# Four column groups of w_in as seven block products each, token-major, then turned

**Trace summary.** The page is one execution under the profiler, slowest core; times in us unless marked ns, Lnnn a source line. Parts: engine busy times, 40 slices in busy tenths (PEclk is TensorE's granted clock), DMA queues, the critical chain, the costliest instruction groups (busy, mean ns, idle before and its releaser), DMA issues.

```text
span 1352.2 us, 13880 instructions
## 1 busy us (share of the span) xinstructions
PE 1071.7 (79%) x5984; PEld 500.5 (37%) x5984; DVE 354.4 (26%) x502; ACT 160.5 (12%) x319; POOL 68.0 (5%) x66
## 2 busy tenths in 40 slices
PE   8999999999986886766566666757565656899998
PEld 4458887446432332222222222323232212233333
DVE  1843736853421121221112120000000000111116
ACT  1112216003210110000000000000000000010002
POOL 0112112310000011000000000000000000000000
PEclk9999999998987888888888888878787877899999
DMA  9637333365999999999999999999999999999981
GB/s 352 228 108 266 125 125 125 125 244 234 426 407 429 429 428 432 427 427 428 429 428 432 430 421 428 413 428 427 415 427 413 423 428 411 389 396 383 395 342 62
DMA packets 89470, 476.15 MB, mean 352 GB/s; under 512 B 10096, under 2 KB 10496, under 8 KB 67904
## 3 DMA queue, kind: packets, MB, share of 16 engines
q1 hardware_dynamic: 83312, 471.88, 85.8%
q0 software_dynamic: 560, 2.88, 0.6%
q10 hardware_dynamic: 5536, 0.47, 0.3%
HBM read 473.12 MB, written 2.10 MB: 351 GB/s over the span
## 4 chain that ended last, share of the span: by engine, by line
DMA 50%; PE 46%; SPq 2%; issue 1%; DVE 0%; ACT 0%; DVEq 0%
DMA ring<-in_w 50%; PE ps L1678 8%; PE ps L1791 7%; PE ps L1973 6%; PE ps L2053 4%; PE ps L1645 4%; PE ps L2148 3%; PE ps L1622 2%; PE ps L2108 2%; PE ps L2166 2%; PE ps L1939 2%; SPq L551 1%; PE ps L1932 1%; PE ps L2121 1%; SPq L470 1%
## 5 line engine op out<-in xcount | busy, mean ns | idle before, releaser
L2053 PE MATMUL ps<-ring,area 128*32 128x512 f32 x1024 | 161.3, 783 | 126.8 <-DMA ring<-in_w 126.8
L1973 PE MATMUL ps<-ring,area 128*32 128x512 f32 x976 | 146.9, 721 | 106.5 <-DMA ring<-in_w 106.5
L1398 DVE TENSOR_TENSOR h<-ps,h 128x2048 f32<-128x2048 f32 x32 | 73.3, 2292 | 288.3 <-PE ps L1939 288.2
L2053 PEld LDWEIGHTS ps<-ring,area 128*32 128x32 f32 x1024 | 42.8, 137 | 232.5 <-issue 232.5
L1678 PE MATMUL ps<-hT,ring 128*128 128x256 f32 x512 | 112.9, 380 | 0.0
L1973 PEld LDWEIGHTS ps<-ring,area 128*32 128x32 f32 x976 | 31.6, 123 | 203.7 <-issue 203.4
L1678 PEld LDWEIGHTS ps<-hT,ring 128*128 128x128 f32 x512 | 96.7, 190 | 13.9 <-issue 1.2
L1453 DVE TENSOR_TENSOR hT<-area,ps 128x128 f32<-128x128 f32 x16 | 4.6, 288 | 317.7 <-ACT area L953 317.7
L2017 PE MATMUL ps<-ring,area 128*32 128x512 f32 x496 | 59.1, 618 | 11.0 <-DMA ring<-in_w 11.0
L1932 PE MATMUL ps<-area,hs 128*128 128x128 f32 x512 | 64.3, 279 | 0.6 <-DVE area L1379 0.6
L2108 PE MATMUL ps<-ring,hT 128*32 128x512 f32 x472 | 57.9, 620 | 7.4 <-DMA ring<-in_w 4.5
(11 more groups left out here) (328 smaller groups left out, 1020.8 us busy)
## 6 DMA issues: line engine op xcount, KB each, us to landing
ring<-in_w SPq DMA_DIRECT2D x126, 2048.0 KB, 20.7
ring<-in_w SPq DMA_DIRECT2D x63, 1024.0 KB, 15.1
ring<-in_w SPq DMA_DIRECT2D x14, 4096.0 KB, 25.1
ring<-in_w_in SPq DMA_DIRECT2D x28, 1024.0 KB, 14.2
ring<-in_w_out SPq DMA_DIRECT2D x16, 1024.0 KB, 8.1
ring<-in_w_pg SPq DMA_DIRECT2D x11, 1024.0 KB, 14.1
area<-in_w SPq DMA_DIRECT2D x2, 2048.0 KB, 14.2
hs<-in_w SPq DMA_DIRECT2D x4, 1024.0 KB, 14.4
```

Of the source, the lines that this page charges most:

```text
L1398: dve.tensor_tensor(h[:, t, :], ps[:, bank:bank + 4, :].rearrange("p b n -> p (b n)"), h[:, t, :], ALU.add).then_inc(acc_done, 1)
L1973: ins = mm(ps[SLOTS * g:SLOTS * g + SLOTS, 0, :], XG[:, b, k, SLOTS * e:SLOTS * e + SLOTS], s[:, D_EXP * kk:D_EXP * kk + D_EXP], start=(k ...
L2053: ins = mm(ps[SLOTS * g:SLOTS * g + SLOTS, 0, :], XG[:, b, k, SLOTS * e:SLOTS * e + SLOTS], s[:, D_EXP * kk:D_EXP * kk + D_EXP], start=(k ...
```

**Timings so far.**

- time, median of 3 runs: 1349.91 us (1349.31 to 1349.97)
- profiled execution, time: 1354.05 us
- profiled execution, span: 1352.2 us
- TensorE busy: 1071.7 us, 79%
- VectorE busy: 354.4 us, 26%
- ScalarE busy: 160.5 us, 12%
- GpSimd busy: 68.0 us, 5%
- chain that ended last: DMA 50%, PE 46%

**Computes.**

```
xn = rmsnorm(h, g_mix)
z  = xn @ w_in                       # [256 x 3584]
x_lru, gate_lru, q, k, v = split(z)  # 1024, 1024, 1024, 256, 256 columns
xc = causal_conv(x_lru)              # 4 taps along the tokens
y_lru = rg_lru(xc) * gelu(gate_lru)  # gates from xc, then a scan along the tokens
y_attn = attention(q, k, v)
h = h + [rmsnorm(y_lru); rmsnorm(y_attn)] @ w_out
h = h + hier_moe(rmsnorm(h))         # 32 experts, all of their weights are streamed
h = h + gate(h) * p
```

**Modification.** Groups 0 to 3 are made token-major, as groups 5 and 6 are: tokens as the held operand (128 tokens x 128 of K), 256 columns of weights as the moving one. Each group is seven products of 8 matmuls: blocks of 128 tokens, 1024 of K and 256 columns. Products 0, 3, 5 and 6 accumulate in one PSUM bank (`lru_x`); product 1, and after it 4 and 2 as one sum, stand in the other (`lru_w`). The order is 0, 1, 3, 4, 5, 2, 6, and what a bank holds is read before the next product goes into it; the banks trade places from group to group. ScalarE reads four of them into `ring` with the token's scale (`read_product`), VectorE adds three (`add_lru`), after which eight transposes a group (`turn_blocks`) make the blocks channel-major and ScalarE copies them out in two operations of 512 (`copy_blocks`). VectorE makes four differences of weight blocks a group (128 x 2048 each). The scale row, its two matmuls and GpSimd's 16 scalings go.

Ring slots 0 to 3 hold ScalarE's copies of the token sums and two difference blocks, so groups 0 to 3 load into the other eight slots; a group's loads wait until the group but one before it is done. All 16 blocks are now finished ahead of the gates. VectorE's attention steps are written out between the differences.

```diff
+IN_SLOTS = (0, 1, 2, 3, 4, 5, 10, 11, 8, 9, 6, 7)
+LRU_ORDER = (0, 1, 3, 4, 5, 2, 6)
+def front_slot(c):
+    if c < BLOCKS_FROM:
+        return IN_SLOTS[c]
+    return 4 + (c - BLOCKS_FROM) % 8 if c < WIN_CHUNKS else c % RING
...
             for g, cols in enumerate(WIN_GROUPS):
+                lru = g - 3
+                if lru == 0:
+                    sp_q.wait_ge(made_dve, 7)
+                    sp_q.wait_ge(products_ps, 3)
+                elif lru > 0:
+                    sp_q.wait_ge(products_ps, PRODUCTS * lru)
+                    if lru > 1:
+                        sp_q.wait_ge(block_ps, lru - 1)
...
             for c in range(16):
+                if c < 8:
+                    sp_q.wait_ge(products_ps, PRODUCTS * (LRU_GROUPS + c // 4))
+                    sp_q.wait_ge(block_ps, LRU_GROUPS - 1 + c // 4)
...
-            def scale_block(c):
-                pool.wait_ge(block_copied, c + 1)
-                piece = xl[:, c, 3:3 + T] if c < CB else gt[:, c - CB, :]
-                pool.tensor_tensor(piece, piece, r_row, ALU.mult).then_inc(in_scaled, 1)
...
+            act.activation(ring[:, 0, :], part(0, 2048), ACT.Copy).then_inc(z_act, 1)
+            act.activation(ring[:, 1, :], hs_flat[:, 2048:4096], ACT.Copy).then_inc(z_act, 1)
...
+            def read_product(g, m, t, n):
+                act.wait_ge(products_ps, lru_made(g, m))
+                act.activation(lru_z(g, t, n), lru_w(g) if m == 4 else lru_x(g), ACT.Copy, scale=rstd[:, t:t + 1]
+                               ).then_inc(z_act, 1)
+            def copy_blocks(g):
+                act.wait_ge(block_ps, g + 1)
+                for b in range(2):
+                    act.activation(dst, ps[:, 2 + b, :].rearrange("p (c t) -> p c t", c=2), ACT.Copy).then_inc(block_copied, 1)
...
+            def lru_column(g):
+                dve.tensor_tensor(t_sums[0], lru_block(g, 0, 1), lru_block(g, 0, 0), ALU.subtract).then_inc(lru_sums, 1)
+            def lru_cross(g):
+                dve.tensor_tensor(t_sums[1], lru_block(g, 1, 1), t_sums[0], ALU.subtract).then_inc(lru_sums, 1)
+            def lru_row(g):
+                dve.tensor_tensor(b12, lru_block(g, 1, 1), b12, ALU.subtract).then_inc(lru_sums, 1)
+            def lru_last(g):
+                dve.wait_ge(products_ps, lru_made(g, 1))
+                dve.tensor_tensor(b21, b21, t_sums[1], ALU.subtract).then_inc(lru_sums, 1)
+            def add_lru(g, m, t, n, first_read):
+                dve.wait_ge(products_ps, lru_made(g, m))
+                dve.wait_ge(z_act, S_COPIES + 4 * g + first_read)
+                dve.scalar_tensor_tensor(out=piece, in0=lru_x(g) if m == 5 else lru_w(g), scalar=rstd[:, t:t + 1], in1=piece,
+                                         op0=ALU.mult, op1=ALU.add).then_inc(z_dve, 1)
...
-            def block_of(c):
-                for kq in range(4):
-                    for kk in range(4):
-                        ins = mm(ps[:, c % 2, 0:T], w[:, kk, P * cb:P * cb + P], hT[:, k, :],
-                                 start=(k == 0), stop=(k == KD - 1))
...
+            def lru_product(out_, y, w, opens):
+                for kk in range(8):
+                    ins = mm(out_, y[:, kk, :], w[:, kk, :], start=(opens and kk == 0), stop=(kk == 7),
+                             skip_group_check=not opens)
+                ins.then_inc(products_ps, 1)
...
+            def turn_blocks(g):
+                pe_.wait_ge(z_dve, 3 * g + 3)
+                pe_.wait_ge(z_act, S_COPIES + 4 * g + 4)
+                for cb in range(4):
+                    for t in range(NT):
+                        ins = pe_.transpose(ps[:, 2 + cb // 2, at:at + P],
+                                            lru_z(g, t, cb // 2)[:, P * (cb % 2):P * (cb % 2) + P], ident[:, :])
+                ins.then_inc(block_ps, 1)
...
-            block_of(13)
+            lru_6(3)
+            turn_blocks(3)
 
             pe_.wait_ge(xc_ready, 2)
...
                 ins.then_inc(gates_ps, 1)
-            block_of(14)
-            block_of(15)
```

More of the change, by code:

```diff
@@ L1092, in _, with qk_mean @@
                 ins.then_inc(pieces_added, 1)
-            for t in range(NT):
+            def qk_mean(t):
                 dve.wait_ge(qsq_ready, t + 1)
@@ L1116, in _, with copy_kT @@
                 dve.wait_ge(qk_ready, t + 1)
-            for t in range(NT):
+            def copy_kT(t):
                 dve.wait_ge(kT_ps, t + 1)
@@ L1138, in convolution, with shift @@
                 ins.then_inc(xc_ready, 1)
-            dve.wait_ge(zeroed, 4)
-            for t in range(NT):
+            def shift(t):
+                if t == 0:
+                    dve.wait_ge(zeroed, 4)
                 dve.wait_ge(S_ready, t + 1)
@@ L1148, in _, with denominators @@
                 dve.tensor_tensor(sk, sink_bc[:, :], mx, ALU.subtract).then_inc(shifted, 1)
-                convolution(t)
-            for t in range(NT):
+            def denominators(t):
                 den = stat[:, 3 * t + 2, :]
@@ L1168, in _ @@
                 ins.then_inc(yat_ready, 1)
+            qk_mean(0)
+            add_lru(0, 1, 0, 0, 1)
+            lru_last(0)
+            qk_turned(0)
+            qk_mean(1)
+            add_lru(0, 5, 1, 1, 3)
+            lru_column(1)
+            add_lru(0, 2, 0, 1, 2)
+            qk_turned(1)
+            copy_kT(0)
+            lru_cross(1)
+            lru_row(1)
+            add_lru(1, 1, 0, 0, 1)
+            lru_last(1)
+            convolution(0)
+            copy_kT(1)
+            lru_column(2)
+            add_lru(1, 5, 1, 1, 3)
+            lru_cross(2)
+            add_lru(1, 2, 0, 1, 2)
+            shift(0)
+            lru_row(2)
+            shift(1)
+            add_lru(2, 1, 0, 0, 1)
+            lru_last(2)
+            convolution(1)
+            lru_column(3)
+            copy_PT(0)
+            add_lru(2, 5, 1, 1, 3)
+            lru_cross(3)
+            add_lru(2, 2, 0, 1, 2)
+            denominators(0)
+            attended(0)
+            lru_row(3)
+            denominators(1)
+            copy_PT(1)
+            add_lru(3, 1, 0, 0, 1)
+            lru_last(3)
+            attended(1)
+            add_lru(3, 5, 1, 1, 3)
+            add_lru(3, 2, 0, 1, 2)
             dve.wait_ge(yT_ps, 1)
@@ L1637, in _ @@
             pe_.transpose(ps[:, 1, 0:P], prm[:, :], ident[:, :]).then_inc(prm_ps, 1)
-            pe_.wait_ge(diag_ready, 1)
-            for t in range(NT):
-                ins = mm(ps[:, 0, P * t:P * t + P], ones_row, r_diag[:, t, :], start=True, stop=True)
-            ins.then_inc(prm_ps, 1)
             def in_product(i, y, w):
@@ new lines, in lru_arrived, with lru_0, lru_1 @@
+            def lru_arrived(g, half):
+                first = BLOCKS_FROM + 4 * g + 2 * half
+                chunk(first)
+                chunk(first + 1)
+            def lru_0(g):
+                lru_arrived(g, 0)
+                if g:
+                    pe_.wait_ge(z_dve, 3 * g)
+                lru_product(lru_x(g), x_block(0, 0), lru_block(g, 0, 0), True)
+            def lru_1(g):
+                lru_arrived(g, 1)
+                if g:
+                    pe_.wait_ge(z_act, S_COPIES + 4 * g)
+                lru_product(lru_w(g), x_block(0, 1), lru_block(g, 1, 0), True)
@@ L1734, in values @@
                 pe_.wait_ge(PT_dve, t + 1)
+                pe_.wait_ge(block_copied, 4 + 2 * t)
                 if t:
```

240 lines of the change are left out of this document (152 added, 88 removed).

**Estimate beforehand.** TensorE was taken to bound the front, and its delay to move the whole stream: +4.3 us ahead of the gates, -2.3 behind, +2.2 for the clock, +4.2 in all; 1349.91 goes to 1354.1, range 1349.9 to 1359.5.

**Outcome.** Run time stayed within half a per cent, up by 0.38%.

The changed kernel takes 1354.64 us (median of 20 runs, 1353.78 to 1369.46), the kernel before 1349.97 beside it (20 runs, 1349.31 to 1353.49): a ratio of 1.0038, with a 95% interval of 1.0026 to 1.0051. Slower by 4.7 us. The ratios leave out runs that the chip disturbed, so a ratio isn't always the quotient of the two medians beside it.

The account below looks back on a forecast made before the run.

Parts of the forecast that it names:

- Matmuls: Groups 0 to 3 on TensorE: 224 instead of 256, 32 fewer (-13.8 us), all from behind the gates.
- The scale row: Ahead of the gates: the two matmuls that spread the scale row go, -0.4 us.
- Turning, the wait at the last one, the second copy of k: Ahead of the gates: 32 transposes +3.5 us, last turning waiting for ScalarE's read +0.75, VectorE's late copy +0.5.
- VectorE: Ahead of the gates: 13 new differences at 2.29 us, 12 additions at 0.5; busy 91.5 of some 118 us, fits.
- Behind the gates: Gates to cross(0): TensorE waits 11.5 us for VectorE's first addition; cross(0) comes 2.3 us earlier after the gates.
- The clock: At cross(0), after the idle: lower clock costs 2.2 us, from below 0, from above 3.4.
- Loads: Weight loads of the groups and w_out: cost 0, covered by products; without cover up to 13.5 us a group.
- Rival 1: At cross(0): clock stays up or its loss falls where TensorE waits anyway; +2.0 us, 1351.9; chance 0.17.
- Rival 2: Ahead of the gates: VectorE falls behind, 3 to 8 us come out, 1357 to 1362; chance 0.15.
- rival 3: Behind the gates: the 32 fewer matmuls pass through to the end, -9.5 us, 1340.4; chance 0.05.
- rival 4: VectorE falling behind and a late load add up, above 1362 us; chance 0.03.

Follow-up runs that it names:

- the first experiment: Kernel before with only blocks 14 and 15 and their ScalarE copies moved ahead of the gates; 1365.0 us, ratio 1.0118.
- the second profile: Changed kernel, unchanged, timed and profiled again beside later follow-up runs; 1354.42 us, ratio 1.0024.
- all seven traces with the idle: Profiles with 11 us idle ahead of cross(0): changed kernel's two, its variants without added matmuls in that idle, and kernel before with blocks 14 and 15 ahead of the gates.
- the third lot: Last of three lots of follow-up runs; kernel before there 1350.27 us (23 runs), changed kernel 1354.42 us.
- the pair of traces above: Two profiles of the changed kernel with the last group's two products and turning moved behind the gates; 1343.19 us without clock loss at the logits, 1346.64 with 3.4 lost.
- the filled kernel: Changed kernel with 12 matmuls of no use between opening(0) and cross(0); 1354.76 us, ratio 1.0039, and again 1354.16, ratio 1.0015.

**Why the prediction was right.**

1354.1 was forecast and 1354.64 measured. Step by step, in the profile:

- Matmuls: 32 fewer, all of them behind the gates. Right; the first experiment shows it apart from everything else.
- The scale row: -0.4 forecast. From the last row of 24 records of the start-up to the first of the w_in pass is 10.41 us (31.52 to 41.93), before 10.85 (30.88 to 41.73): -0.44. The start-up itself ended 0.64 later than before's in this execution and 0.63 earlier in the next one, which isn't the change's; with it the gates stand at 209.15 for 208.9 forecast.
- Turning, the wait at the last one, the second copy of k: +3.5, +0.75 and +0.5 forecast. From the start of the w_in pass to the gates is 167.22 us, in both profiles of the changed kernel, before 162.84: +4.38 for 4.75. The last turning waits 0.61. scores(0) waits about 0.3: the product in front (L1817) starts at 129.49 and takes 3.45, VectorE's second copy of k ends at 133.08, the scores start at 133.22. So +3.5 stands, and the two small terms were 0.14 and 0.2 too large.
- VectorE: a difference took 2.28 to 2.29 us (2.29 taken), an addition of a product 0.48 (0.5 taken). Over the stretch it was busy for 86.3 us, 91.5 forecast. No wait of TensorE for it ahead of the gates but that 0.3.
- Behind the gates: 11.5 of idle forecast, 11.30; cross(0) 2.3 earlier after the gates, 2.21.
- The clock: 2.2 forecast. From cross(0) to the next product is 6.21 us for 3.43, 2.8 lost, and 5.57 in the second profile, 2.1 lost; over all seven traces with the idle it is 1.6 to 2.8.
- Loads: no wait of TensorE, 0 forecast.
- From the product behind cross(0) to the last transposes ahead of the logits: 86.41 us before and after, so nothing was caught up, as forecast.

The sum up to the logits: -0.44 + 4.38 - 2.21 + 2.78 = +4.5 in the first profile and +3.9 in the second, for +4.2 forecast and 4.7 and 4.2 by the medians, beside the result and in the third lot.

What the prediction didn't have is the logits. It set the profiled execution of before against its median, 4.1 apart, without asking where they part, and gave the changed kernel's profiled execution as 1358.2, 2.7 above the 1355.54 measured. That execution lost 3.4 us there,

```profile
322.47 5.34 PE L1872 MATMUL ps<-area,hT 128*128 128x36 f32 x32
327.61 5.35 PE L1791 MATMUL ps<-ring,area 128*128 128x512 f32 x8
```

where the changed kernel's took 3.66 and 3.68 and lost 1.7 further on (338.95, 5.38). This is 1.7 of the 3.3 us by which the two spans (1.4 apart) and the medians (4.7 apart) disagree; another 1.9 lies behind the first gather, where the changed kernel's profile took 1008.4 us and that of before 1010.2. Of the 23 runs of before in the third lot 13 lie from 1349.2 to 1350.3 and 10 from 1352.2 to 1354.7; the lower ones are about where its two profiles (1354.05 and 1352.64) would be without their 3.4. That the lower ones are the executions without the loss is likely by the pair of traces above, and by the first experiment, where 11.1, 2.6 and a whole 1.7 make up the 15.3 measured; but no profile of before without it was caught. If so, the changed kernel, with its 1.7 in each trace, pays up to 1.7 us more there than most executions of before; with all of it the sum would be +5.6 to +6.2 for the measured +4.2 to +4.7, so some of it went unseen elsewhere, and the microsecond by which the stretch behind the first gather varies doesn't let it be told more closely. The mechanism was forecast and is shown; that the total came within 0.5 us, with this term left out, is in part luck.

Rival 1 (clock kept) is refuted at the wait by cross(0) at 6.38; nor did keeping the clock there give its 1351.9: the filled kernel took 1354.76 and 1354.16. Rival 2 (VectorE behind) by the list of waits, rival 3 (the count passes through) by 11.30 us of idle, rival 4 by the absence of both VectorE's waits and late loads.

**What to carry to other kernels.**

Count where the removed matmuls stood, not only how many they are: work behind the start of a chain that another engine runs is free as long as the chain outlasts it, and work ahead of it costs in full. When a faster form takes the cover away, look for something that the chain doesn't read and put it behind the chain's start; here that turned +0.4% into -0.4%. And before a price is read from one profile, ask what that execution did at other than its usual clock: its distance from the median of the runs is a row to find.

**What the hardware showed that I had not expected.**

The granted clock can fall in a stretch where TensorE never stops for a microsecond: in the logits there is one pause of 0.78 us, then matmuls of 36 columns back to back, and the clock fell to 0.50 some 2 us behind the pause (317.2 for 315.07) in one execution, and not at all in another of one and the same program. Filling an idle of 11.30 us with matmuls of no use kept the clock there and saved 2.1 to 2.7 us on the spot, of which by medians and ratios no more than 1.2 reached the end.
